# Three fp32r passes for four heads' sums, and a reordered run-up to the branch products, in an eight-core decoder layer

## The chip, the cores and the metric
One Trainium2 chip, eight cores. All run the same program, each for its own 64 of the 512 tokens, with no exchange between them. The metric is the device time of one execution in microseconds (us), that of the slowest core; the time of a kernel is the median of its runs.

## What is computed
A hybrid decoder layer (512 tokens, width 1024): `h` is the normed input; `h @ w_in` gives eight parts. One branch is an RG-LRU, the other HGRN2 with eight heads; both are gated, multiplied by `w_branch_a` and `w_branch_b`, mixed, multiplied by `w_out` and added to `x`; a gated FFN with a causal convolution follows.

```python
h = rmsnorm(x, norm_pre_mix)
xa, ga, q, fz, vi, og, gate_a, gate_b = jnp.split(h @ w_in, split_idx, axis=-1)
ya = rg_lru(causal_dwconv(xa, conv_a_w, conv_a_b), ...) * gelu(ga)
ob = hgrn2(q, fz, vi, lb)
yb = headnorm(ob) * hg_norm_g * silu(og)
mix = sigmoid(gate_a) * (ya @ w_branch_a) + sigmoid(gate_b) * (yb @ w_branch_b)
x = x + rmsnorm(mix @ w_out, norm_post_mix)
up = causal_dwconv(rmsnorm(x, norm_pre_ffn) @ w_up, conv_f_w, conv_f_b)
u_gate, u_val = jnp.split(up, 2, axis=-1)
x = x + rmsnorm((gelu(u_gate) * u_val) @ w_down, norm_post_ffn)
```

## The kernel before, in words
Weights come in tiles of 1 MB (128 partitions x 2048 floats), in the order of the list `LOAD`, all asked for by SyncE (SP) one after the other; each waits until the buffer that it goes to is free (lines 468 to 483). Buffers are a ring of 8, and others that lie over memory no longer used (`JOIN`, line 109). `tile_done` counts the tiles that TensorE has used up, so TensorE must use them in the order of the list `TILES`.

What every token of the window needs (`fz`, `xa`, and `v` of heads 0, 1, 2 and 7) is made with operands split in a high and a low part of type fp32r, in three passes: high by high, low by high, high by low (`over_tokens`, lines 1359 to 1374). What only the core's own 64 tokens and 2 before them (`M` = 66) need is made in fp32: `own_rounds` (64 tokens, line 1272) and `halo_rounds` (the tokens before, line 1282).

The heads are done in eight steps j. In a step TensorE makes `fz`, then the LRU gates of the head before (`gate`, line 1410), then `xa`, then products that fill in (`SLOTS`, line 41), then the scores `pre_p` in bank 4 (`attend`, line 1423). VectorE makes the decays (`decays`), the convolution (`conv`, line 1010, four steps over `xa`'s bank), the low part of its result (`xc_split`), the recurrence of the head before (`recur`, line 1034), and brings the scores to memory (`state`, line 1068). ScalarE makes sigmoids, logarithms and roots of the LRU (`gates`, `logs`, `root`, lines 652 to 677), with a table load between the functions of the two kinds.

Heads 0, 1, 2 and 7 (`DIRECT`) multiply scores by `v` (`outputs`, line 1436). Heads 3 to 6 (`JOINT`) have no `v`: their scores are kept in `a_joint` (4 token blocks x 4 heads x 66 tokens) and multiplied by `h` itself, over tokens: `h_summed(k)`, line 1453, k = 0 to 7, one for each 128 channels of `h`: four fp32 matmuls of 264 columns into bank 2 or 3. ScalarE copies each sum to `h_sum` (`h_sum_copy`, line 713), and `joint_outputs` (line 1462) multiplies `h_sum` by the weights `v1`: 32 fp32 matmuls of 66 columns.

The end of the heads is written out by hand. TensorE (lines 1508 to 1550): sums 0 to 3, attend(7), gate(7), sums 4 to 7, outputs(7), joint outputs; then the branch products `za` (of `ya`) and `zb` (of `yb`), each with a first half of the channels (`zaa`, `zba`) and a second (`zab`, `zbb`); then the turning of `mix` (`turn_own`, line 1549), `w_out`, and the FFN. ScalarE (lines 785 to 812): h_sum_copy(0), `xc_hi` of head 7, a table load, copies 1 to 3, gates(7), copy 4, logs(7), copies 5 and 6, root(7), copy 7, and the outputs' norms. VectorE (lines 1095 to 1122), for j = 7: decays, clamp(6), log_diff(6), conv(7), xc_split(7), recur(6), state(7); then head 7's own clamp, log_diff, recur and `yb`.

After the joint outputs SP asks for four weight tiles (`up0a` to `up1b`) and then loads the residual `x` and gains again, in 18 transfers (lines 501 to 520; two more at line 523); VectorE first uses them at line 1155.

Of the kernel before, what the change touches and what calls it, by code (L numbers as in the profile page):

```python
# [12 lines left out]
P = 128  # L13
D = 1024
# [26 lines left out]
SLOTS = [["gaa", "gab"], ["oga"], ["ogb"], ["gAa"], ["gAb"], ["gBa"], ["gBb"], ["v1"]]  # L41
# [23 lines left out]
for _f in ("zaa", "zba", "zab", "zbb", "outa", "outb"):  # L65
    TILES += pair(_f)
# [20 lines left out]
def n_split(n):  # L87
# [19 lines left out]
R_V, R_PART0, R_PART0_TOO, R_PART1, R_PART1_TOO, R_H, R_H2, R_H3, R_H4, R_LRU, R_LRU_TOO = range(RING, RING + 11)  # L107
MORE_RING = RING + 11
JOIN = {R_V: "v1b", R_PART0: f"P{HEADS - 2}", R_PART0_TOO: f"P{HEADS - 2}", R_PART1: f"P{HEADS - 1}",
        R_PART1_TOO: f"P{HEADS - 1}", R_H: "v1b", R_H2: "v1b", R_H3: f"P{HEADS - 1}", R_H4: f"P{HEADS - 1}", R_LRU: "za1a", R_LRU_TOO: "za1a"}  # L110
# [44 lines left out]
def layer(nc, x, mask_in, wts, par, lru, gains, out):  # L155
    ctx = ExitStack()
    with ctx:
# [66 lines left out]
        res, res_end = over(off_v + WT * 4)  # L224
        x_own = res("x_own", [P, HALF])
        x_halo = res("x_halo", [P, QUART])
        g_post = res("g_post", [P, HALF + QUART])
        g_pref = res("g_pref", [P, HALF + QUART])
        g_postf = res("g_postf", [P, HALF])
        assert res_end[0] <= top[0]  # L230

# [29 lines left out]
        a_pre = new("a_pre", [P, NT, M])  # L261
        a_joint = new("a_joint", [P, NT, len(JOINT), M])
# [19 lines left out]
        lru_w = at("lru_w", [P, HEADS, 2, P], F32, off_l)  # L282
        early, _ = over(off_xc)
# [13 lines left out]
        assert tail_end[0] <= top[0]  # L297

        w_raw.append(at(f"w_raw{R_V}", [P, WT], F32, off_v))
# [15 lines left out]
        h_acc = [bank[b][:, 0:JW] for b in (B_OWN, B_HALO)]  # L315
# [47 lines left out]
        att_ready = sem("att_ready")  # L363
        h_sum_done = sem("h_sum_done")
# [101 lines left out]
        @block.sync  # L466
        def _(sp):
            def tile(n):

                slot, m = RAW_SLOT[n], RAW_PRIOR[n]  # L470
                if m in SPLIT:
                    sp.wait_ge(lo_ready, n_split(m + 1))
                elif m >= 0:
                    sp.wait_ge(tile_done, m + 1)
                elif slot in (R_V, R_H, R_H2):
                    sp.wait_ge(tile_done, TILE["v1b"] + 1)
                elif slot in (R_PART0, R_PART0_TOO):
                    sp.wait_ge(tile_done, TILE[f"P{HEADS - 2}"] + 1)
                elif slot in (R_PART1, R_PART1_TOO, R_H3, R_H4):
# [24 lines left out]

            def by_quarters(dst, src, done):
                for q in range(4):
                    sp.dma_start(dst[Q * q:Q * q + Q, :], src(Q, QUART * q, QUART)).then_inc(done, 16)

            def gain(g):
                return lambda n, c, w: gains[g:g + 1, c:c + w].to_broadcast([n, w])  # L510

            for n in LOAD[4:]:
                if n == TILE["up2a"]:

                    sp.wait_ge(tile_done, TILE["v1b"] + 1)
                    by_halves(x_own, lambda n, c, w: x[PRE + HALO:T, c:c + w], x_again)
                    by_quarters(x_halo, lambda n, c, w: x[PRE:PRE + Q, c:c + w], x_again)
# [69 lines left out]
        def _(act):  # L587
# [124 lines left out]

            def h_sum_copy(k):
                act.wait_ge(h_sum_done, k + 1)
                A(h_sum[:, k, :, :].rearrange("p a b -> p (a b)"), h_acc[k % 2], ACT.Copy).then_inc(h_sum_read, 1)
# [21 lines left out]
            for j in range(HEADS):  # L737
# [47 lines left out]
                if j == HEADS - 1:  # L785
                    h_sum_copy(0)

# [8 lines left out]
            h_sum_copy(1)  # L796
# [87 lines left out]
        def _(dve):  # L884
# [197 lines left out]

            def yb_make(i0, i1, exp):
# [11 lines left out]
            for j in range(HEADS):  # L1095
# [9 lines left out]
                if 0 < j < HEADS - 1:  # L1105
                    split_lo(TILE[f"P{j + 1}"])
                conv(j)
# [7 lines left out]
                state(j)  # L1115
# [37 lines left out]
            dve.wait_ge(x_again, 6 * 16)  # L1153
            dve.wait_ge(g_late_landed, 12 * 16)
# [58 lines left out]
            dve.wait_ge(g_postf_landed, 2 * 16)  # L1213
# [9 lines left out]
        def _(pe):  # L1223
# [212 lines left out]
            def outputs(j):  # L1436
                pe.wait_ge(att_ready, j + 1)
                pe.wait_ge(pre_ready, j + 1)
                i = DIRECT.index(j)
                pe.wait_ge(own_read, READ["v0.3"])  # L1440
                if i:
                    pe.wait_ge(o_read, i)
                for t in range(NT):
                    ins = MM(o_p, v_tm[:, i, t, :], a_pre[:, t, :], start=t == 0, stop=t == NT - 1)
                ins.then_inc(o_done, 1)
# [7 lines left out]
            def h_summed(k):  # L1453

                if k >= 2:
                    pe.wait_ge(h_sum_read, k - 1)
                for t in range(NT):
                    ins = MM(h_acc[k % 2], h_tok[:, t, P * k:P * k + P], a_joint[:, t, :, :].rearrange("p a m -> p (a m)"),  # L1458
                             start=t == 0, stop=t == NT - 1)
                ins.then_inc(h_sum_done, 1)  # L1460

            def joint_outputs(tiles):

                landed(tiles)
                pe.wait_ge(sg_ready, HEADS)
                pe.wait_ge(h_sum_read, KD)
                for i in range(len(JOINT)):
                    for k in range(KD):
                        c = HALF * (k % KT) + P * i
                        ins = MM(o_joint[:, M * i:M * i + M], w_raw[RAW_SLOT[tiles[k // KT]]][:, c:c + P], h_sum[:, k, i, :],  # L1470
                                 start=k == 0, stop=k == KD - 1)
                ins.then_inc(tile_done, 2)
# [34 lines left out]

            pe.wait_ge(own_read, READ["gB~"])
# [12 lines left out]
            zaa, zab, zba, zbb = (tiles_of(w, h) for w in ("za", "zb") for h in "ab")  # L1521
            za_halo, zb_halo = bank[3][:, 0:QUART], bank[3][:, QUART:2 * QUART]
            landed(zaa)
            pe.wait_ge(ya_ready, KT)
            own_rounds(zaa, ya, 0, bank[2], True, False)
            summed(KT - 1)
            halo_rounds(zaa, ya, 0, za_halo, True, False).then_inc(tile_done, 2)
            joint_summed()
            landed(zba)
# [3 lines left out]
            halo_rounds(zba, yb, 0, zb_halo, False, False).then_inc(tile_done, 2)  # L1533
            landed(zab)
            pe.wait_ge(ya_ready, HEADS - 1)
            own_rounds(zab, ya, KT, bank[2], False, False, range(KT - 1))
            halo_rounds(zab, ya, KT, za_halo, False, False, range(KT - 1))
            pe.wait_ge(ya_ready, HEADS)
            own_rounds(zab, ya, KT, bank[2], False, True, [KT - 1]).then_inc(za_own, 1)
# [3 lines left out]
            halo_rounds(zab, ya, KT, za_halo, False, True, [KT - 1]).then_inc(tile_done, 2)  # L1543
# [3 lines left out]
            pe.wait_ge(pre_ready, HEADS)  # L1547
            pe.wait_ge(att_ready, HEADS)
# [196 lines left out]
```

## Time and profile before

| | us |
|---|---|
| median of 3 runs (lowest, highest) | 360.04 (359.34, 361.11) |
| the profiled execution, its own time | 358.46 |
| span of its slowest core, core 2 | 356.6 |
| spans of the eight cores | 355.6 to 356.6 |
| mean granted TensorE clock of the cores | 0.995 to 0.999 |

The span runs from the first to the last instruction of a core; 1.9 us of the execution lie around it. PE is TensorE's matmul, PEld its weight load, DVE is VectorE, ACT is ScalarE, SPq is SyncE issuing transfers. An fp32 matmul stands in the trace as two records, each with a weight load; an fp32r matmul as one. Where records of a group overlap, the timeline's duration runs to the end of the last, while the chain of waits counts each from the end of the one before.

### The profile page before, as it was taken

The numbers are of one execution on the slowest core, as the hardware profiler recorded it, in microseconds if no ns is written. First come the engines' busy times: TensorE is split into PE (matmuls) and PEld (weight loads), VectorE is DVE, ScalarE is ACT, GpSimd is POOL, SyncE is SP. The second block draws the span as 40 slices with busy tenths as digits, with TensorE's granted clock in tenths as the row PEclk, the third lists the DMA queues.
The fourth block names the chain that finished last, engine by engine and source line by source line (L and its number), as shares of the span: only waits on it lengthen the run. The fifth ranks groups of instructions, "written<-read, shape, count | busy, mean of one in ns | idle before, by whom it ended". The sixth has DMA issues, their size and how long they took to land.

```text
span 356.6 us, 6815 instructions; the slowest of 8 cores (355.6 to 356.6 us)
## 1 busy us (share of the span) xinstructions
PE 346.2 (97%) x2847; PEld 209.8 (59%) x2847; DVE 175.1 (49%) x371; ACT 140.5 (39%) x242; POOL 43.5 (12%) x81
## 2 busy tenths in 40 slices
PE   6999999999999999999999999999999999999993
PEld 3678467377685857677685878844343544336331
DVE  1774734306859574876858771301431255423701
ACT  3553611037483644657463556220011432223211
POOL 2001003007041140505041211000000000000000
PEclk9999999999999999999999999999999999999997
DMA  7999999587473709173553999059999999999971
GB/s 214 312 320 288 343 322 298 190 230 244 131 223 118 237 11 274 73 229 127 190 164 115 285 341 319 4 157 300 291 352 344 324 339 351 312 329 339 344 282 29
DMA packets 13505, 86.43 MB, mean 242 GB/s; under 512 B 1697, under 2 KB 2209, under 8 KB 3490
## 3 DMA queue, kind: packets, MB, share of 16 engines
q1 hardware_dynamic: 13474, 86.00, 74.9%
q8 instruction: 22, 0.36, 0.4%
q14 instruction: 9, 0.07, 0.1%
HBM read 85.73 MB, written 0.26 MB: 241 GB/s over the span
## 4 chain that ended last, share of the span: by engine, by line
PE 88%; DMA 4%; ACT 3%; DVE 3%; issue 1%; SPq 0%; ACTq 0%
PE bank L1277 26%; PE bank L1287 13%; PE bank L1369 8%; PE bank L1373 8%; PE bank L1370 8%; PE bank L1658 5%; DMA w_raw<-weights_dram 4%; PE bank L1470 2%; PE bank L1266 2%; PE bank L1431 2%; PE bank L1458 2%; PE bank L1262 2%; PE bank L1261 2%; PE bank L1381 1%; PE bank L1419 1%; PE bank L1640 1%
## 5 line engine op out<-in xcount | busy, mean ns | idle before, releaser
L1369 PE MATMUL bank<-h_hi,w_hi 128*128 128x512 f32 x128 | 51.8, 405 | 0.0
L1370 PE MATMUL bank<-h_lo,w_hi 128*128 128x512 f32 x128 | 50.4, 394 | 0.0
L1277 PE MATMUL bank<-w_raw,g_f 128*32 128x512 f32 x320 | 36.3, 594 | 0.0
L1277 PE MATMUL bank<-w_raw,h_own 128*32 128x512 f32 x320 | 36.0, 595 | 0.0
L1373 PE MATMUL bank<-h_hi,w_lo 128*128 128x512 f32 x128 | 32.4, 395 | 0.0
L1369 PEld LDWEIGHTS bank<-h_hi,w_hi 128*128 128x128 f32 x128 | 24.1, 188 | 6.3 <-issue 0.4
L1373 PEld LDWEIGHTS bank<-h_hi,w_lo 128*128 128x128 f32 x128 | 24.1, 188 | 5.7
L1370 PEld LDWEIGHTS bank<-h_lo,w_hi 128*128 128x128 f32 x128 | 24.1, 188 | 5.1
L1017 DVE SCALAR_TENSOR_TENSOR xc<-bank,pv,xc 128x512 f32<-128x512 f32 (+3 forms) x32 | 23.9, 747 | 2.7 <-PE bank L1373 1.9
L889 DVE TENSOR_TENSOR w_lo<-w_raw,w_hi 128x2048 fp32r<-128x2048 f32 x10 | 22.9, 2285 | 3.5 <-ACT w_hi L596 3.5
L570 POOL TENSOR_TENSOR k_t<-k_t,f_t 128x445 f32<-128x445 f32 x8 | 8.1, 1007 | 133.9 <-DVE f_t L997 133.9
L1186 DVE TENSOR_SCALAR u_c<-bank,pv 128x64 f32<-128x64 f32 x22 | 6.5, 337 | 33.0 <-ACT u_c L855 33.0
L1277 PEld LDWEIGHTS bank<-w_raw,h_own 128*32 128x32 f32 x320 | 9.6, 110 | 21.2 <-issue 21.0
L1277 PEld LDWEIGHTS bank<-w_raw,g_f 128*32 128x32 f32 x320 | 9.8, 110 | 18.8 <-issue 17.9
L992 DVE TENSOR_SCALAR f_t<-k_t,hc 128x512 f32<-128x512 f32 x8 | 3.9, 487 | 33.6 <-ACT k_t L756 33.6
L596 ACT ACTIVATE w_hi<-w_raw 128x2048 fp32r<-128x2048 f32 x9 | 17.2, 1916 | 5.5 <-DMA w_raw<-weights_dram 5.4
L1658 PE MATMUL bank<-w_raw,yf 128*64 128x512 f32 x88 | 19.3, 595 | 0.0
L791 ACT ACTIVATE xc_hi<-xc 128x512 fp32r<-128x512 f32 x8 | 5.0, 630 | 35.3 <-DVE xc L1017 35.3
L1287 PE MATMUL bank<-w_raw,h_own 128*32 128x256 f32 x320 | 18.7, 379 | 0.0
L1287 PE MATMUL bank<-w_raw,g_f 128*32 128x256 f32 x320 | 18.2, 379 | 0.0
L1195 DVE SCALAR_TENSOR_TENSOR u_c<-bank,pv,u_c 128x64 f32<-128x64 f32 x88 | 17.8, 274 | 0.0
L1287 PEld LDWEIGHTS bank<-w_raw,h_own 128*32 128x32 f32 x320 | 10.4, 110 | 10.3 <-issue 4.8
(233 smaller groups left out, 544.4 us busy)
## 6 DMA issues: line engine op xcount, KB each, us to landing
w_raw<-weights_dram SPq DMA_DIRECT2D x77, 1024.0 KB, 15.6
x_in<-x_dram SPq DMA_DIRECT2D x4, 512.0 KB, 11.7
lru_w<-lru_w_dram SPq DMA_DIRECT2D x1, 1024.0 KB, 21.3
valid<-there_dram SPq DMA_DIRECT2D x1, 256.0 KB, 23.5
x_own<-x_dram SPq DMA_DIRECT2D x2, 128.0 KB, 15.0
g_post<-gains_dram SPq DMA_DIRECT2D x2, 128.0 KB, 13.0
g_pref<-gains_dram SPq DMA_DIRECT2D x2, 128.0 KB, 11.2
g_postf<-gains_dram SPq DMA_DIRECT2D x2, 128.0 KB, 27.2
```

What stands on the lines that cost most here:

```text
L570: G.tensor_tensor(k_t[:, 0:PRE - 1], k_t[:, 0:PRE - 1], dec[:, 1:PRE], ALU.mult).then_inc(kd_ready, 1)
L596: A(w_hi[PART_SLOT[n]][:, :], w_raw[RAW_SLOT[n]][:, :], ACT.Copy).then_inc(hi_ready, 1)
L889: V.tensor_tensor(w_lo[PART_SLOT[n]][:, :], w_raw[RAW_SLOT[n]][:, :], w_hi[PART_SLOT[n]][:, :].bitcast(F32), ALU.subtract).then_inc(lo_rea ...
L1017: V.scalar_tensor_tensor(out=xc[j % 2][:, step:T], in0=bank[B_XA][:, 0:T - step], scalar=pcol(j, LRU_TAPS - 1 - step), in1=xc[j % 2][:, st ...
L1195: V.scalar_tensor_tensor(out=uc[:, v, :], in0=src[:, t:t + OWN], scalar=col(pv, O_FFN + FPB * (4 * g + v) + t), in1=uc[:, v, :], op0=ALU.m ...
L1261: MM(psum, xh, part_of(w_hi, n, k), start=first, stop=False)
L1277: ins = MM(acc[Q * q:Q * q + Q, :], x[:, k0 + k, t:t + Q], w_raw[RAW_SLOT[tiles[q // 2]]][:, HALF * k:HALF * k + HALF], start=first and k ...
L1287: ins = MM(acc[Q * q:Q * q + Q, :], x[:, k0 + k, 0:Q], w_raw[RAW_SLOT[tiles[q // 2]]][:, c:c + QUART], start=first and k == 0, stop=last a ...
L1369: MM(psum, part_of(w_hi, k), h_hi[:, k, :], start=k == 0, stop=False)
L1370: MM(psum, part_of(w_hi, k), h_lo[:, k, :], start=False, stop=False)
L1373: ins = MM(psum, part_of(w_lo, k), h_hi[:, k, :], start=False, stop=k == KD - 1)
L1658: ins = MM(bank[2][OWN * b:OWN * b + OWN, :], yf[:, kb, :], w_raw[RAW_SLOT[n]][:, HALF * (2 * b + k):HALF * (2 * b + k) + HALF], start=kb ...
```

## The change
The eight sums `h_summed` are made in three passes of fp32r: `a_joint` and `h_tok` are split into high parts (`tokens_hi`, ScalarE, five copies) and low parts (`tokens_lo`, VectorE, five subtractions), behind the last `xa`, as the high parts lie over `h_hi` and `h_lo`. The sums go to banks 0, 4 and 5 in turn instead of 2 and 3. In TensorE's order `za`'s first half stands ahead of attend(7) and sum 0; sums 1 to 7 wait for state(7), which moves ahead of conv(7) on VectorE; copies 0 and 1 both stand ahead of `xc_hi` on ScalarE. outputs(7) waits for six copies. summed(3) stands inside `joint_outputs`. `zb`'s own rounds of both halves stand ahead of its halo rounds. The residual and the late gains move to the memory of the LRU's work tiles and of `v_tm`, so their load waits for `ya_ready`, and they come in 7 transfers instead of 20. The tiles of `zaa` are asked for where those of `v1` were, `v1` behind them; `up0a` and `up1a` go to the buffers over the LRU's weights.

```diff
-SLOTS = [["gaa", "gab"], ["oga"], ["ogb"], ["gAa"], ["gAb"], ["gBa"], ["gBb"], ["v1"]]
+SLOTS = [["gaa", "gab"], ["oga"], ["ogb"], ["gAa"], ["gAb"], ["gBa"], ["gBb"], ["zaa", "v1"]]
...
-for _f in ("zaa", "zba", "zab", "zbb", "outa", "outb"):
+for _f in ("zab", "zba", "zbb", "outa", "outb"):
...
+        a_lo = at("a_lo", [P, NT, JW], F32R, off_a)
+        a_hi = at("a_hi", [P, NT, JW], F32R, off_h + size([P, KD, JW]))
+        h_tok_lo = at("h_tok_lo", [P, NT, D], F32R, off_v)
+        h_tok_hi = at("h_tok_hi", [P, NT, D], F32R, off_h + 2 * WT * 4)
...
-        h_acc = [bank[b][:, 0:JW] for b in (B_OWN, B_HALO)]
+        h_acc = [bank[b][:, 0:JW] for b in (B_FZ, B_KT, B_S)]
...
             def by_halves(dst, src, done):
-                for c in range(2):
-                    sp.dma_start(dst[OWN * c:OWN * c + OWN, own_of], src(OWN, HALF * c, HALF)).then_inc(done, 16)
+                sp.dma_start(dst[:, own_of], src(2, OWN, HALF)).then_inc(done, 16)
...
+                    sp.wait_ge(ya_ready, HEADS)
                     sp.wait_ge(tile_done, TILE["v1b"] + 1)
...
+            def tokens_hi():
+
+                act.wait_ge(att_ready, HEADS - 1)
+                act.wait_ge(pre_ready, HEADS - 1)
+                act.wait_ge(tile_done, LAST_P + 1)
+                A(a_hi[:, :, :], a_joint[:, :, :, :].rearrange("p t a m -> p t (a m)"), ACT.Copy).then_inc(a_hi_ready, 1)
+                for c in range(4):
+                    part = (slice(None), slice(None), slice(QUART * c, QUART * c + QUART))
+                    A(h_tok_hi[part], h_tok[part], ACT.Copy).then_inc(tok_hi_ready, 1)
...
                 if j == HEADS - 1:
+                    tokens_hi()
                     h_sum_copy(0)
+                    h_sum_copy(1)
...
-            h_sum_copy(1)
             h_sum_copy(2)
...
+            def tokens_lo():
+
+                dve.wait_ge(a_hi_ready, 1)
+                V.tensor_tensor(a_lo[:, :, :], a_joint[:, :, :, :].rearrange("p t a m -> p t (a m)"),
+                                a_hi[:, :, :].bitcast(F32), ALU.subtract).then_inc(a_lo_ready, 1)
+                for c in range(4):
+                    part = (slice(None), slice(None), slice(QUART * c, QUART * c + QUART))
+                    dve.wait_ge(tok_hi_ready, c + 1)
+                    V.tensor_tensor(h_tok_lo[part], h_tok[part], h_tok_hi[part].bitcast(F32), ALU.subtract)\
+                        .then_inc(tok_lo_ready, 1)
...
+                if j == HEADS - 1:
+                    tokens_lo()
+                    state(j)
                 conv(j)
...
-                state(j)
+                if j < HEADS - 1:
+                    state(j)
...
             def h_summed(k):
 
-                if k >= 2:
-                    pe.wait_ge(h_sum_read, k - 1)
+                if k >= 3:
+                    pe.wait_ge(h_sum_read, k - 2)
+                if k % 2 == 0:
+                    pe.wait_ge(tok_lo_ready, k // 2 + 1)
+                acc, chans = h_acc[k % 3], slice(P * k, P * k + P)
                 for t in range(NT):
-                    ins = MM(h_acc[k % 2], h_tok[:, t, P * k:P * k + P], a_joint[:, t, :, :].rearrange("p a m -> p (a m)"),
-                             start=t == 0, stop=t == NT - 1)
+                    MM(acc, h_tok_hi[:, t, chans], a_hi[:, t, :], start=t == 0, stop=False)
+                    MM(acc, h_tok_hi[:, t, chans], a_lo[:, t, :], start=False, stop=False)
+                for t in range(NT):
+                    ins = MM(acc, h_tok_lo[:, t, chans], a_hi[:, t, :], start=False, stop=t == NT - 1)
                 ins.then_inc(h_sum_done, 1)
...
-            pe.wait_ge(pre_ready, HEADS - 1)
-            pe.wait_ge(att_ready, HEADS - 1)
-            for k in range(KT):
+            own_rounds(zaa, ya, 0, bank[2], True, False)
+            halo_rounds(zaa, ya, 0, za_halo, True, False).then_inc(tile_done, 2)
+            attend(HEADS - 1)
+            pe.wait_ge(sg_ready, HEADS)
+            pe.wait_ge(o_read, KT - 1)
+            pe.wait_ge(a_lo_ready, 1)
+            h_summed(0)
+            pe.wait_ge(pre_ready, HEADS)
+            pe.wait_ge(att_ready, HEADS)
+            for k in range(1, KT):
                 h_summed(k)
-            attend(HEADS - 1)
             pe.wait_ge(conv_step, LRU_TAPS * HEADS)
             gate(HEADS - 1)
             for k in range(KT, KD):
...
             joint_outputs([TILE["v1a"], TILE["v1b"]])
...
+            own_rounds(zab, ya, KT, bank[2], False, True).then_inc(za_own, 1)
             joint_summed()
+            halo_rounds(zab, ya, KT, za_halo, False, True).then_inc(tile_done, 2)
             landed(zba)
             pe.wait_ge(o_read, O_ALL)
             pe.wait_ge(yb_ready, KT)
             own_rounds(zba, yb, 0, bank[0], True, False)
...
             own_rounds(zbb, yb, KT, bank[0], False, True).then_inc(zb_own, 1)
-            halo_rounds(zab, ya, KT, za_halo, False, True, [KT - 1]).then_inc(tile_done, 2)
+            halo_rounds(zba, yb, 0, zb_halo, False, False).then_inc(tile_done, 2)
             halo_rounds(zbb, yb, KT, zb_halo, False, False, range(KT - 1))
```

## Rows read from the trace of the kernel before

**Rows 1.** The page: busy us, share of the span and instructions of each engine.
```profile
PE 346.2 (97%) x2847; PEld 209.8 (59%) x2847; DVE 175.1 (49%) x371; ACT 140.5 (39%) x242; POOL 43.5 (12%) x81
```
**Rows 2.** Stages: length, busy us (instructions) by engine; granted clock, transfers' share, GB/s.
```profile
206.99:226.31 19.32, 18.30 (x90) 15.12 (x88) 10.03 (x15) 11.19 (x19) 1.27 (x1) 1.00 0.81 272
...
233.62:255.24 21.62, 21.62 (x254) 8.34 (x255) 3.90 (x10) 2.18 (x6) 0.00 (x0) 1.00 0.90 255
```
**Rows 3.** Timeline of TensorE: start us, us, instruction, records [idle before, released by].
```profile
206.99 5.50 PE L1458 MATMUL bank<-a_joint,x_in 128*128 128x264 f32 x24
213.01 2.05 PE L1458 MATMUL bank<-a_joint,x_in 128*128 128x264 f32 x8 [0.51 <-ACT h_sum L715]
...
223.58 2.05 PE L1458 MATMUL bank<-a_joint,x_in 128*128 128x264 f32 x8 [0.51 <-ACT h_sum L715]
```
**Rows 4.** The chain that ended last: start us, us, line and records.
```profile
198.31 1.87 PE bank L1373 x8
...
226.47 7.15 PE bank L1470 x64
233.62 3.57 PE bank L1277 x32
...
237.55 1.86 PE bank L1287 x32
```
**Rows 5.** Weight loads by line: busy us, mean ns of one.
```profile
L1373 PEld LDWEIGHTS bank<-h_hi,w_lo 128*128 128x128 f32 x128 | 24.1, 188 | 5.7
...
L1470 PEld LDWEIGHTS bank<-h_sum,w_raw 128*128 128x128 f32 x64 | 7.2, 192 | 0.0
```
**Rows 6.** Timeline of ScalarE.
```profile
207.61 0.63 ACT L677 ACTIVATE l_th<-l_th 128x512 f32<-128x512 f32 x1 [0.76 <-DVE l_th L1032]
...
210.62 0.63 ACT L791 ACTIVATE xc_hi<-xc 128x512 fp32r<-128x512 f32 x1 [1.26 <-DVE xc L1017]
...
217.08 0.69 ACT L656 ACTIVATE l_r<-bank,pv 128x512 f32<-128x512 f32 x1 [1.60 <-PE bank L1421]
...
219.96 1.28 ACT L801 ACT_TABLE_LOAD   x1
...
223.16 0.65 ACT L715 ACTIVATE h_sum<-bank 128x264 f32<-128x264 f32 x2
```
**Rows 7.** The wide copies and subtractions by line: busy us, mean ns of one.
```profile
L596 ACT ACTIVATE w_hi<-w_raw 128x2048 fp32r<-128x2048 f32 x9 | 17.2, 1916 | 5.5 <-DMA w_raw<-weights_dram 5.4
...
L889 DVE TENSOR_TENSOR w_lo<-w_raw,w_hi 128x2048 fp32r<-128x2048 f32 x10 | 22.9, 2285 | 3.5 <-ACT w_hi L596 3.5
```
**Rows 8.** Timeline of VectorE.
```profile
207.49 3.10 DVE L1017 SCALAR_TENSOR_TENSOR xc<-bank,pv,xc 128x512 f32<-128x512 f32 x4
211.28 0.69 DVE L1023 TENSOR_TENSOR xc_lo<-xc,xc_hi 128x512 fp32r<-128x512 f32 x1 [0.69 <-ACT xc_hi L791]
...
212.61 1.23 DVE L1041 TENSOR_TENSOR_SCAN l<-l_r,l_i 128x512 f32<-128x512 f32 x1
...
216.19 0.37 DVE L1078 COPY a_pre<-bank 128x198 f32<-128x198 f32 x1 [2.09 <-PE bank L1433]
```
**Rows 9.** Transfers on SP's queue; the residual's first use; the last weight tile; its products (chain).
```profile
236.89 1.21 SPq L503 DMA_DIRECT2D x_own<-x_dram  x2
...
248.60 5.74 SPq L483 DMA_DIRECT2D w_raw<-weights_dram  x8
...
260.37 0.68 DVE L1155 TENSOR_TENSOR h<-x_own,g_pref 128x512 f32<-128x512 f32 x1
...
L483 SPq DMA_DIRECT2D w_raw<-weights_dram x1: 3068/3068/3068, 313.7 to 313.7; - x1
...
DMA to landing us min/median/max: 34.0/34.0/34.0
...
335.18 15.63 PE bank L1658 x72
```

More of the change, by code:

```diff
@@ L103 @@
 GELU_S = 0.7978845608028654
[L107 to L110, printed above, removed]
+R_V, R_V2, R_PART0, R_PART0_TOO, R_PART1, R_PART1_TOO, R_H, R_H2, R_H3, R_H4, R_LRU, R_LRU_TOO = range(RING, RING + 12)
+MORE_RING = RING + 12
+JOIN = {R_V: "v1a", R_V2: "v1a", R_PART0: f"P{HEADS - 2}", R_PART0_TOO: f"P{HEADS - 2}", R_PART1: f"P{HEADS - 1}",
+        R_PART1_TOO: f"P{HEADS - 1}", R_H: "v1b", R_H2: "v1b", R_H3: "v1a", R_H4: "v1a", R_LRU: "za1a", R_LRU_TOO: "za1a"}
 def free_after(n):
@@ L223, in layer @@
         junk = at("junk", [P, D], F32, off_vt)
[L224 to L230, printed above, removed]
         h_own = new("h_own", [P, KD, M])
@@ L261, in layer @@
         a_pre = new("a_pre", [P, NT, M])
+        off_a = top[0]
         a_joint = new("a_joint", [P, NT, len(JOINT), M])
@@ L282, in layer @@
         lru_w = at("lru_w", [P, HEADS, 2, P], F32, off_l)
+        res, res_end = over(off_l)
+        x_own = res("x_own", [P, HALF])
+        x_halo = res("x_halo", [P, QUART])
+        g_post = res("g_post", [P, HALF + QUART])
+        g_postf = res("g_postf", [P, HALF])
+        assert res_end[0] <= top[0]
+        g_pref = at("g_pref", [P, HALF + QUART], F32, off_vt)
         early, _ = over(off_xc)
@@ L296, in layer @@
         junk_t = tail("junk_t", [P, HALF + QUART])
-        assert tail_end[0] <= top[0]
-        w_raw.append(at(f"w_raw{R_V}", [P, WT], F32, off_v))
+        assert tail_end[0] <= off_l
+        for s in range(2):
+            w_raw.append(at(f"w_raw{R_V + s}", [P, WT], F32, off_v + WT * 4 * s))
         for s in range(2 * PARTS):
@@ L363, in layer @@
         att_ready = sem("att_ready")
+        a_hi_ready = sem("a_hi_ready")
+        a_lo_ready = sem("a_lo_ready")
+        tok_hi_ready = sem("tok_hi_ready")
+        tok_lo_ready = sem("tok_lo_ready")
         h_sum_done = sem("h_sum_done")
@@ L474, in tile @@
                     sp.wait_ge(tile_done, m + 1)
-                elif slot in (R_V, R_H, R_H2):
+                elif slot in (R_V, R_V2, R_H3, R_H4):
+                    sp.wait_ge(h_sum_done, KD)
+                elif slot in (R_H, R_H2):
                     sp.wait_ge(tile_done, TILE["v1b"] + 1)
@@ L501, in by_halves, with tokens @@
             def by_halves(dst, src, done):
-                for c in range(2):
-                    sp.dma_start(dst[OWN * c:OWN * c + OWN, own_of], src(OWN, HALF * c, HALF)).then_inc(done, 16)
+                sp.dma_start(dst[:, own_of], src(2, OWN, HALF)).then_inc(done, 16)
             def by_quarters(dst, src, done):
-                for q in range(4):
-                    sp.dma_start(dst[Q * q:Q * q + Q, :], src(Q, QUART * q, QUART)).then_inc(done, 16)
+                sp.dma_start(dst, src(4, Q, QUART)).then_inc(done, 16)
             def gain(g):
-                return lambda n, c, w: gains[g:g + 1, c:c + w].to_broadcast([n, w])
+                return lambda c, n, w: gains[g:g + 1, 0:c * w].rearrange("o (c w) -> c o w", c=c).to_broadcast([c, n, w])
+            def tokens(t0):
+                return lambda c, n, w: x[t0:t0 + n, :].rearrange("n (c w) -> c n w", c=c)
             for n in LOAD[4:]:
                 if n == TILE["up2a"]:
+                    sp.wait_ge(ya_ready, HEADS)
                     sp.wait_ge(tile_done, TILE["v1b"] + 1)
-                    by_halves(x_own, lambda n, c, w: x[PRE + HALO:T, c:c + w], x_again)
-                    by_quarters(x_halo, lambda n, c, w: x[PRE:PRE + Q, c:c + w], x_again)
+                    by_halves(x_own, tokens(PRE + HALO), x_again)
+                    by_quarters(x_halo[:, :], tokens(PRE), x_again)
                     for g, t in ((G_POST, g_post), (G_PREF, g_pref)):
@@ L1212, in _ @@
             gated(N_UPG - 1)
-            dve.wait_ge(g_postf_landed, 2 * 16)
+            dve.wait_ge(g_postf_landed, 16)
             dve.wait_ge(d_squared, 1)
@@ L1442, in outputs @@
                     pe.wait_ge(o_read, i)
+                if j == HEADS - 1:
+                    pe.wait_ge(h_sum_read, 6)
                 for t in range(NT):
@@ L1471, in joint_outputs @@
                                  start=k == 0, stop=k == KD - 1)
+                    if i == 1:
+                        summed(KT - 1)
                 ins.then_inc(tile_done, 2)
@@ L1506, in _ @@
                     attend(j)
+            zaa, zab, zba, zbb = (tiles_of(w, h) for w in ("za", "zb") for h in "ab")
+            za_halo, zb_halo = bank[3][:, 0:QUART], bank[3][:, QUART:2 * QUART]
+            landed(zaa)
+            pe.wait_ge(ya_ready, KT)
             pe.wait_ge(own_read, READ["gB~"])
-            pe.wait_ge(pre_ready, HEADS - 1)
-            pe.wait_ge(att_ready, HEADS - 1)
-            for k in range(KT):
+            own_rounds(zaa, ya, 0, bank[2], True, False)
[8 more added lines that the diff above has]
+            for k in range(1, KT):
                 h_summed(k)
-            attend(HEADS - 1)
             pe.wait_ge(conv_step, LRU_TAPS * HEADS)
@@ L1519, in _ @@
             joint_outputs([TILE["v1a"], TILE["v1b"]])
[L1521 to L1527, printed above, removed]
+            landed(zab)
+            pe.wait_ge(ya_ready, HEADS)
+            own_rounds(zab, ya, KT, bank[2], False, True).then_inc(za_own, 1)
             joint_summed()
+            halo_rounds(zab, ya, KT, za_halo, False, True).then_inc(tile_done, 2)
             landed(zba)
@@ L1532, in _ @@
             own_rounds(zba, yb, 0, bank[0], True, False)
[L1533 to L1539, printed above, removed]
             landed(zbb)
```

11 lines of the change are left out of this document (4 added, 7 removed).

## Prediction
> **What bounds the kernel now.** I read the busy shares first: TensorE is busy for 97% of the span [rows 1], so a change counts by what it does to TensorE's queue: columns taken off it, or waits put on it. The second view cuts the span into stages. From the last `xa` product (ends at 206.99) to the start of the joint outputs (226.31) TensorE works 18.30 of 19.32 us; from the joint outputs' end (233.62) to the turning of `mix` (255.24) it works all 21.62 us, both at granted clock 1.00, the 2.4 GHz level [rows 2]. Third, TensorE's own timeline: the 1.02 us of idle time are two waits of 0.51 us for ScalarE's copy of `h_sum`, and the 64 records of the eight `h_summed` sums fill most of the rest [rows 3]. So nothing off TensorE bounds this stage today; VectorE and ScalarE have slack there, 10.03 and 11.19 of 19.32 us busy [rows 2]. The question is whether what the change puts on those two still fits.
>
> **The fp32r sums.** Now each `h_summed` is 4 fp32 matmuls, 8 records, 2.05 us [rows 3]; eight are 16.4 us by that row, or 14.7 by the gapless 5.50 us of 24 records. After it is 12 fp32r matmuls of 264 columns, 96 in all. No row shows an fp32r matmul that short. Nearest: 8 fp32r matmuls of 512 columns take 1.87 us, 0.234 each; 264/512 of that is 0.121. Below, the narrowest row with a full 128x128 load per record gives 7.15/64 = 0.112 [rows 4]. Above, a weight load is shown as 188 ns [rows 5]; if loads could not follow each other faster, each matmul takes 0.188. I take 0.121: the joint outputs' loads are shown as 192 ns and yet follow each other every 112 ns, so that duration is latency, not rate. A sum is then 1.45 us (1.34 to 2.26) and all eight 11.6 (10.8 to 18.0).
> By the Trainium skill ("TensorE: Matmul & The Clock Gate", section on LDWEIGHTS) a load takes its columns over 1.2 GHz, 107 ns for 128 whatever the contraction. By that, as an estimate, the columns bind and the sums take some 10.8 us; by the 188 ns of the row, 18.0. The joint outputs' 112 ns side with the page, for fp32 weights; no run here shows it for fp32r.
>
> **What is new on ScalarE.** `tokens_hi` stands behind root(6), which ends at 207.61 + 0.63 = 208.24, and `xa` is done by then. One copy of 1056 columns and four of 1024: between 0.63 us for 512 [rows 6] and 1.916 for 2048 [rows 7] that is 1.09 and 1.06. So `a_hi` is ready at 209.3 and the four parts of `h_tok_hi` at 210.4, 211.5, 212.5, 213.6.
>
> **What is new on VectorE, and this is the path.** `tokens_lo` waits for `a_hi` and then subtracts 1056 columns and four times 1024. Between 0.69 for 512 [rows 8] and 2.285 for 2048 [rows 7]: 1.26 and four times 1.23 with the gap, so 209.35 to 215.65. Behind it on VectorE's queue stand state(7), conv(7), xc_split(7) and recur(6). state(7), a copy of 0.37 and a predicated one that I put at 0.25 for its third of the columns, is done at 216.3; conv(7), which ran at 207.49, now runs 216.3 to 219.4 (3.10).
> TensorE meanwhile: za's first half at 206.99 takes 3.57 + 1.86 = 5.43 [rows 4], to 212.4; its tiles are asked for where `v1`'s were, so they have landed. attend(7) takes 1.1 (from the sum before it, which ended at 213.01 + 2.05 = 215.06, to VectorE's read at 216.19) [rows 3, 8], to 213.6; h_summed(0) to 215.0. h_summed(1) may not start before state(7), as its bank is that of the scores: **a new stall of 1.3 us**. From 216.35 three sums last to 220.7. gate(7) wants `xc_lo`: xc_hi 219.4 to 220.05, xc_lo to 220.75. Stall under 0.1 (0.4 with matmuls at 0.112).
> The rest hangs on ScalarE. recur(6) ended 2.56 us after xc_split began [rows 8], now at 222.7; gates(7) waits for it and takes three times 0.69, to 224.8; copy(4) 0.4; table load and logs as from 219.96 to the next copies at 223.16, 3.2, to 228.4; copies 5 and 6 take 0.65, to 229.05, beside VectorE's log_diff; root 0.63, 229.2 to 229.85; copy(7) 0.4, to 230.25 [rows 6]. outputs(7) now waits for copy 5, and the joint outputs for copy 7: they start at 230.3 where they started at 226.31. With gate(7) as six fp32r matmuls of 0.234, 1.4, and outputs(7) at 0.84 (225.63 to 226.47) [rows 3, 4], TensorE's own work would end near 228.8, so **some 1.5 us of waiting are ScalarE's**, and the time of an fp32r matmul does not matter up to about 0.135.
>
> **What is given back.** The joint outputs take the same 7.31. From their end to the turning of `mix` 21.62 us remain less za's first half, 5.43: 16.19. The product summed(3) moves from one side to the other and cancels. zb's own rounds now have 56 halo records between them and the turn instead of 32, 3.3 us instead of 1.86 by the row of 32 [rows 4], so VectorE's gating of `mix` stays covered: I cost it at nothing. Sum: 226.31 to 255.24 was 28.93; now 28.93 − 5.43 = 23.50 from 230.3, so the turn comes at 253.8 instead of 255.24: −1.4. For the steps from engine to engine, 0.03 each (xc_hi's end at 211.25 to 211.28) [rows 6, 8] and partly counted already, I give 0.1 back: **−1.3 us**. After the turn nothing differs on TensorE.
>
> **The transfers.** 20 residual and gain transfers become 7 (18 become 6 here, two become one later); SP spends 236.89 to 248.60, 11.7 us, on the 18 ahead of the next weight tile, 0.65 each [rows 9]; the six that take their place need about 4. They start some 4 us later, behind the joint outputs' end at 237.6, so issue ends near 243 and the next weights leave 5 us sooner than at 248.60. The residual is first used at 260.37 [rows 9], 17 us after that, and two weight tiles fewer (`up0a`, `up1a`, now asked for after gate(7)) stand ahead of it in the queue. Cost: nothing; it would show only if it landed over 16 us after its issue. The last weight tile matters more: asked for at 313.7 it lands 34.0 later, at 347.7, and its eight matmul records, the last of 72 that end at 350.8, start near 349.1 [rows 9]: slack 1.4 us, the size of my gain. As two tiles move into the idle time of the transfers ahead of the joint outputs' end, I take the stream as 2 to 3 us earlier too, and the slack as kept.
>
> **Against which time.** The profiled execution took 358.46 us (span 356.6); minus 1.3 is 357.2. The median of the runs shown, 360.04, is 1.6 higher, with runs from 359.34 to 361.11; the forecast on that scale is **358.7**.
>
> **Rivals.**
> *The loads bind the fp32r sums (slower).* Place: h_summed 1 to 7. At 0.188 a sum is 2.26: three from 216.35 end at 223.1, gate(7) at 224.5, four more at 233.6, copy(7) at 234.0; the joint outputs start there, 3.7 us past my forecast: +2.4, 362.4. It decides from where they start past 231.6: sums of about 1.9, 0.16 per matmul. For: 188 ns is what every load row shows. Against: the 112 ns rows. 0.07.
> *VectorE's queue is not in the way (faster).* If the subtractions ran beside state(7) in time or at twice the rate, TensorE alone would set the stage: 5.43 + 1.1 + 11.6 + 1.4 + 0.84 = 20.4, joint outputs at 227.4, 2.9 earlier still, −4.2: 355.8. For: all the new waits hang on one queue. Against: state(7) stands behind all five on one queue, and the rows have subtractions of this kind at 1.04 ns a column at both sizes. 0.07.
> *The gain is lost later or the path is a little longer.* The tail's loads stay where they are, and the last tile's slack of 1.4 is eaten; or copies and subtractions over four pieces cost 0.2 more each, 1 us on the path. Then −0.3 to +0.5: 359.7 to 360.5. For: that slack is real and small. Against: SP's shorter batch. 0.14.
> *Forecast*, 0.72: −0.5 to −2.0 for 0.6 us either way on the path's terms, six of them interpolated.
>
> **How the numbers follow.** About 0.5%, 1.8 us, is what a measurement of this kernel can tell from no change. My forecast lies inside that. Of its 0.72, 0.17 are over 1.8 with the spread of runs; with the faster rival 0.24. Slower: the loads 0.07 and 0.02 of the third. Same: 0.67. The range leaves out the two outer rivals: from −2.6 to +1.2, 357.4 to 361.2.
>
> **What would show it.** Right: `L1458`'s successor spaced near 0.12 us; a stall of about 1.3 us on TensorE ended by VectorE's scores; conv(7) near 216 instead of 207.5; joint outputs starting near 230.3, after a copy of `h_sum`; the turn of `mix` some 1.3 us earlier; no wait for weights in the last 100 us. Wrong: fp32r matmuls spaced near 0.19; joint outputs ahead of 229 or behind 232; a wait of the down products for their tiles.

## The result, and the profile after

The changed kernel takes 388.75 us (median of 4 runs, 388.29 to 394.47) where the kernel before, beside it, takes 360.18 (359.34 to 361.11): a ratio of 1.078, 95% interval 1.074 to 1.081, so 28 us slower. The forecast was 358.7, in a range from 357.4 to 361.2. In some runs one die or single cores show a lower granted clock whatever the kernel; the ratios leave those runs out, so ratios are quoted, and medians only where no run was disturbed.

The profiled execution took 388.72 us, and its cores differ as those of before do not: 368.8 to 387.0 us. The rows are of core 4, the slowest. First the page: busy times, then rows of the span in 40 slices of 9.7 us.

```profile
PE 350.1 (90%) x2879; PEld 211.7 (55%) x2879; DVE 180.1 (47%) x376; ACT 144.9 (37%) x247; POOL 46.1 (12%) x81
...
PE   7899999999999999999999999994099994999973
...
PEclk9999999999999999999999999999569998999999
DMA  7999999492827182909099982519965999999301
```

TensorE was busy for 97% of the span [rows 1] and is so for 90%: there is a hole from 261 to 281 us (the digits 4 and 0) and a smaller one at 319 to 329 (4), and the granted clock is near half, the 1.2 GHz level, for most of 271 to 290 (PEclk 5 and 6). Ahead of the first hole, at 252 to 261, stands a slice with transfers at 1 tenth. Neither hole lies in the part for which the sum was made. That part, on TensorE's timeline:

```profile
205.64 2.03 PE L1412 MATMUL bank<-h_hi,w_lo 128*128 128x512 f32 x8
207.60 3.64 PE L1316 MATMUL bank<-w_raw,ga_fm 128*32 128x512 f32 x32
...
214.19 0.39 PE L1502 MATMUL bank<-a_hi,h_tok_hi 128*128 128x264 f32 x1
...
216.12 0.36 PE L1502 MATMUL bank<-a_hi,h_tok_hi 128*128 128x264 f32 x1 [0.19 <-DVE a_pre L1105]
...
217.66 0.28 PE L1502 MATMUL bank<-a_hi,h_tok_hi 128*128 128x264 f32 x1
...
219.12 0.28 PE L1502 MATMUL bank<-a_hi,h_tok_hi 128*128 128x264 f32 x1
...
229.60 3.76 PE L1515 MATMUL bank<-h_sum,w_raw 128*128 128x66 f32 x32 [0.31 <-ACT h_sum L738]
...
253.05 0.47 PE L1420 MATMUL bank<-ident,mix_t 64*128 64x64 f32 x8
```

A sum of 12 fp32r matmuls takes 219.12 − 217.66 = 1.46 us, 0.122 each (2.05 us before [rows 3]). The joint outputs start 22.00 us after the last `xa`, and `mix` is turned 45.45 us after it, where before it was 255.24 − 206.99 = 48.25 [rows 2, 3]: **2.8 us gained**. The loss begins where the residual is first used. TensorE's two longest waits, and then its waits for `up` and `down` weights in all (by line: busy, mean ns of one, idle time before):

```profile
281.27 0.70 PE L1420 MATMUL bank<-ident,h 64*128 64x64 f32 x8 [15.67 <-DVE h L1204]
...
325.22 5.20 PE L1316 MATMUL bank<-w_raw,g_f 128*32 128x512 f32 x32 [5.44 <-DMA w_raw<-weights_dram]
```

```profile
L1316 PE MATMUL bank<-w_raw,g_f 128*32 128x512 f32 x320 | 40.1, 645 | 7.2 <-DMA w_raw<-weights_dram 7.2
...
L1703 PE MATMUL bank<-w_raw,yf 128*64 128x512 f32 x88 | 20.9, 602 | 3.1 <-DMA w_raw<-weights_dram 3.1
```

One wait of 15.67 us for `h`, the first sum with the residual and its gain, then 7.2 us for `up` tiles and 3.1 for `down` tiles. The chain of waits says what `h` waited for, a gain and not the residual itself:

```profile
238.83 3.21 SPq L516
...
242.08 4.08 SPq L513
...
246.20 3.93 SPq L516
...
250.18 2.54 SPq L513
...
252.75 24.74 DMA g_pref<-gains_dram
...
277.59 0.69 DVE h L1194
...
303.39 40.26 DMA w_raw<-weights_dram
...
352.07 27.04 DMA w_raw<-weights_dram
```

The first of the six merged transfers is issued in 0.68 us (238.11); each of the five behind it holds SyncE for 2.5 to 4.1 us, where one of the 18 took 0.65 [rows 9]. The residual has landed 15.6 us after that first issue; the sixth transfer, a gain, lands 24.7 us after it was begun, 39.4 after the first. The weights asked for behind them are on the chain for the rest of the kernel. What the transfers did from 246 to 261 us stands in the transfers' view of that stretch (packets and rate; the same view of the kernel before reads 1551 packets, 4.74 MB, 316 GB/s):

```profile
DMA packets 648, 1.05 MB, mean 70 GB/s; under 512 B 30, under 2 KB 350, under 8 KB 633
...
q1 hardware_dynamic: 646, 1.01, 18.6%
```

18.6% of 16 engines is, on average, the time of three; that of the other thirteen went unused for 15 us, in a stretch in which the kernel before moves 316 GB/s. Until 256.88 SyncE was held at the issues and could not ask for weights; from then on it asked for them, yet the rate stayed at 44 to 98 GB/s up to 261.

### The profile page after: what moved, and what is told of

Read it like the earlier page. It is cut to its first block, busy times and chain, and to the rows that moved or that the text cites. A ratio compares the mean times of both kernels' runs of the same rounds, so it can differ in the third digit from the quotient of the medians.

```text
span 387.0 us, 6881 instructions; the slowest of 8 cores (368.8 to 387.0 us)
## 1 busy us (share of the span) xinstructions
PE 350.1 (90%) x2879; PEld 211.7 (55%) x2879; DVE 180.1 (47%) x376; ACT 144.9 (37%) x247; POOL 46.1 (12%) x81
## 4 chain that ended last, share of the span: by engine, by line
PE 55%; DMA 27%; SPq 6%; DVE 6%; ACT 3%; issue 1%; DVEq 0%; ACTq 0%
DMA w_raw<-weights_dram 21%; PE bank L1316 12%; PE bank L1408 8%; PE bank L1412 7%; PE bank L1409 7%; DMA g_pref<-gains_dram 6%; PE bank L1326 6%; SPq L494 2%; PE bank L1515 2%; SPq L513 2%; SPq L516 2%; PE bank L1305 2%; PE bank L1470 1%; PE bank L1300 1%; PE bank L1301 1%
## 5 line engine op out<-in xcount | busy, mean ns | idle before, releaser
L1316 PE MATMUL bank<-w_raw,g_f 128*32 128x512 f32 x320 | 40.1, 645 | 7.2 <-DMA w_raw<-weights_dram 7.2
L1316 PE MATMUL bank<-w_raw,h_own 128*32 128x512 f32 x320 | 36.0, 595 | 0.0
L1316 PEld LDWEIGHTS bank<-w_raw,g_f 128*32 128x32 f32 x320 | 10.9, 118 | 29.0 <-issue 28.6
L1703 PE MATMUL bank<-w_raw,yf 128*64 128x512 f32 x88 | 20.9, 602 | 3.1 <-DMA w_raw<-weights_dram 3.1
L1316 PEld LDWEIGHTS bank<-w_raw,h_own 128*32 128x32 f32 x320 | 9.6, 110 | 21.2 <-issue 21.0
L579 POOL TENSOR_SCALAR xc<-valid,pv 128x512 f32<-128x512 f32 x8 | 15.5, 1941 | 28.9 <-DMA valid<-there_dram 28.9
```

What stands on the lines that cost most here:

```text
L579: G.tensor_scalar(xc[j % 2][:, :], valid[:, :], pcol(j, C_B), None, ALU.mult).then_inc(bias_ready, 1)
L1316: ins = MM(acc[Q * q:Q * q + Q, :], x[:, k0 + k, t:t + Q], w_raw[RAW_SLOT[tiles[q // 2]]][:, HALF * k:HALF * k + HALF], start=first and k ...
L1703: ins = MM(bank[2][OWN * b:OWN * b + OWN, :], yf[:, kb, :], w_raw[RAW_SLOT[n]][:, HALF * (2 * b + k):HALF * (2 * b + k) + HALF], start=kb ...
```

## The experiments

Theory A: a merged transfer, whose pattern on the memory side begins with a dimension of 2 or 4, runs on that many of the 16 DMA engines; everything behind it is late. Rivals: the residual's new place and wait (B), the clock or the new waits on the path (C), a large transfer that is slow in itself (D).

**e1: the change with 20 transfers again.** Places, waits and order stay as changed.

```diff
-                sp.dma_start(dst[:, own_of], src(2, OWN, HALF)).then_inc(done, 16)
+                for c in range(2):
+                    sp.dma_start(dst[OWN * c:OWN * c + OWN, own_of], src(OWN, HALF * c, HALF)).then_inc(done, 16)
```

> The changed kernel with its residual and gains in 20 transfers again (2 for each set of halves, 4 for each set of quarters); memory, order and waits stay as changed. Theory A (a merged transfer runs on a few of the 16 DMA engines, and the weights queued behind it wait for these): all of the loss goes, and the gain of the rest shows; the turn of mix stood 45.45 us after the last xa in the changed kernel (207.60 to 253.05) where it stood 48.25 (206.99 to 255.24), so 2.8 us under the kernel before, 357 to 358. Rival B (the residual comes late because it now waits for ya and the joint outputs): it stays above 375. Rival C (TensorE's clock falls for the new waits and short passes, whatever the transfers): 362 to 375, with a granted clock below 0.99 around 215 to 235.

Measured: ratio 0.991 (0.988 to 0.994), 3.2 us faster than before. B and C fall: with the same places, waits, passes and order the loss is gone. In the profiled execution the last early gain lands 13 to 16 us after the first issue, on every core.

**e2: the kernel before with only its transfers merged** (the reverse of the diff above, in the old place).

> The kernel before with nothing changed but the residual and gains in 7 transfers, each with an outermost count of 2 or 4. Theory A: nearly the whole loss, 378 to 392, with the transfers' share down near 0.2 for over 10 us and TensorE waiting for the residual near 260 to 280. Rivals B and C: 360, as the old place and the old sums are kept.

Measured: 393.77 us (two runs), ratio 1.093 (1.089 to 1.098). The merging alone costs 33.6 us, a little over the range expected, and more than the whole change does.

**e3, e4: the two batches apart.** e3 merges only the late gain (`g_postf`), e4 only the six early transfers. The edit of e4, against the change:

```diff
-                    by_halves(g_postf, gain(G_POSTF), g_postf_landed)
+                    for c in range(2):
+                        sp.dma_start(g_postf[OWN * c:OWN * c + OWN, :],
+                                     gains[G_POSTF:G_POSTF + 1, HALF * c:HALF * c + HALF].to_broadcast([OWN, HALF])).then_inc(g_postf_landed, 16)
```

> After the change, but only the late gain (g_postf) still comes in one merged transfer; the 18 early ones are separate again. Base: the kernel with all 20 separate measured 0.991 of before, about 357. Theory A by bytes (the merged transfer puts its 128 rows of 2 KB on two engines, 131 KB each; sixteen engines moved 255 to 272 GB/s, so one moves about 17 GB/s and needs some 7.7 us, and the part of every later weight tile on those two engines comes that much later): +4 to +8, ratio 1.002 to 1.013. Theory A by issue (what costs is only the time for which SyncE is held up at the issue, 2.45 us in the changed kernel's trace): 0 to +2.5, ratio 0.991 to 0.998. Theory of the new place alone: ratio 0.991.

> After the change, but only the six early transfers are merged; the late gain comes in two separate ones again. Theory A by bytes: two engines carry three times 131 KB and three times 32 KB, 0.49 MB each, 29 us at 17 GB/s; less the slack that the weight stream has, +18 to +27 over the kernel with 20 transfers: ratio 1.04 to 1.067. Theory A by issue: SyncE is held up from 238.1 to 256.9, 18.7 us, where 20 transfers took some 11.7: +5 to +9, ratio 1.005 to 1.016. The two doses of this run and of the run with the late one alone should add up to the 1.078 of the changed kernel if both batches act in the same way.

Measured: e3 1.020 (1.016 to 1.024), e4 1.049 (1.047 to 1.050). Over e1 that is 0.0286 and 0.0573, 10.3 and 20.6 us of 359. Their sum, 0.086, is what the changed kernel has over e1: 1.078 − 0.991 = 0.087. The two batches act alike and add. Held issues alone (0 to 2.5 and 5 to 9 us) are refuted as the whole price; the bytes on two engines fit e4 (18 to 27 expected) and are too little for e3 (4 to 8). SyncE's queue shows what that sum left out, first in e3 (core 3), then in e1 (core 4):

```profile
247.10 5.24 SPq L494 DMA_DIRECT2D w_raw<-weights_dram  x8
252.38 0.61 SPq L538 DMA_DIRECT2D g_postf<-gains_dram  x1
253.04 22.52 SPq L494 DMA_DIRECT2D w_raw<-weights_dram  x6
```

```profile
254.90 1.23 SPq L514 DMA_DIRECT2D g_postf<-gains_dram  x2
256.17 15.74 SPq L494 DMA_DIRECT2D w_raw<-weights_dram  x6
```

The merged transfer of 256 KB is itself asked for in 0.61 us, but six weight tiles behind it take SyncE 22.52 us, against 15.74 behind the pair in e1. The first of them makes the difference: in e3 its issue lasts 17.86 us and it lands 41.5 us after it was begun, in e1 0.59 and 29.2. That this hold is the rest of e3's price is read from these two traces; no run tries it by itself.

**e5: 7 transfers from an input laid out by rows.** The host copies the residual and gains (no arithmetic) into `rest`, 128 rows in the order of the partitions.

```diff
-                sp.dma_start(dst[:, own_of], src(2, OWN, HALF)).then_inc(done, 16)
+                sp.dma_start(dst[:, own_of], rest[src, :, own_of]).then_inc(done, 16)
```

> The changed kernel with its 7 transfers of the same sizes, but from an input that holds the residual and the gains as 128 rows, so that the outermost count of each transfer is 128 on both sides. Theory A: as fast as with 20 transfers or up to 1 us faster (SP issues 6 instead of 18), 356 to 358. Rival D (a single larger transfer is itself slow, or its 128 short rows are): above 375. Rival B: above 375.

Measured: ratio 0.990 (0.986 to 0.993); the profiled execution took 356.06 us. D falls: as many transfers of the same size cost nothing. Nor does merging gain anything clear: e5 and e1 lie within each other's intervals. The timeline of its SyncE queue, and the transfers from 246 to 261 us:

```profile
237.78 0.36 SPq L513 DMA_DIRECT2D x_own<-rest_dram  x1
...
241.54 0.49 SPq L516 DMA_DIRECT2D g_pref<-rest_dram  x1
242.07 6.04 SPq L494 DMA_DIRECT2D w_raw<-weights_dram  x8
```

```profile
DMA packets 1366, 4.80 MB, mean 320 GB/s; under 512 B 158, under 2 KB 542, under 8 KB 926
```

The batch is asked for in 4.3 us (237.78 to 242.07), the prediction's "about 4", against 18.8 (238.11 to 256.88) in the changed kernel, and the stream moves 320 GB/s where the changed kernel moved 70.

**e7: e5, with the 2 or 4 written as an outermost dimension.** The same bytes, the same rows.

```diff
-                sp.dma_start(dst[:, own_of], rest[src, :, own_of]).then_inc(done, 16)
+                sp.dma_start(dst[:, own_of], rest[src, :, own_of].rearrange("(c n) w -> c n w", c=2)).then_inc(done, 16)
```

> The kernel with the residual and the gains laid out by rows in the input (7 transfers, ratio 0.990), with the very same bytes from the same places to the same places; only the pattern on the memory side is written with an outermost dimension of 2 or 4, as the changed kernel has it, instead of one dimension of 128 rows. Theory A1 (the outermost count as written sets the number of engines): as the changed kernel, ratio 1.06 to 1.095, and each of these transfers raises its semaphore by 2 or 4 and not by 16. Theory A2 (what counts is how the bytes lie in memory, or the gaps in the changed kernel's pattern): as without the split, ratio 0.985 to 0.994.

Measured: ratio 0.992 (0.990 to 0.994). Theory A as I had worded it (the count as written) falls: groups that follow each other evenly run as one. The trace says where they become one: its records of these transfers carry the same destination sizes as e5's (128, 1), where those of the changed kernel carry (1, 128); which suggests that the pattern was one dimension of rows already when the chip got it.

**e8, e9: groups that can't be read as one.** An unused row behind each group; 2 or 4 groups in e8, 16 groups of 8 rows in e9.

```diff
-                sp.dma_start(dst[:, own_of], rest[src, :, own_of]).then_inc(done, 16)
+                sp.dma_start(dst[:, own_of], rest_h[src, :, 0:P // GROUPS_H, :]).then_inc(done, 16)
```

> The residual and gains laid out by rows in the input, 7 transfers, but with an unused row behind each half (64 rows) and each quarter (32 rows), so that the pattern is 2 or 4 groups that cannot be read as one run of 128 rows. Theory A1b (the number of groups on the outermost dimension, once what is evenly spaced is taken as one, sets the number of engines): as the changed kernel, ratio 1.06 to 1.095, these transfers raise their semaphore by 2 or 4. Theory A3 (what hurt was the source: pieces of rows of x 4 KB apart, and the same gain row read for 64 partitions; rows one behind the other are fast whatever the groups): ratio 0.985 to 0.996.

> As the kernel with the unused rows, but 16 groups of 8 rows with an unused row behind each: the same 7 transfers, the same bytes, as uneven a pattern. Theory A1b: 16 engines, ratio 0.985 to 0.996, semaphores raised by 16. If any broken-up pattern is slow whatever its count: ratio above 1.03. Theory A3: 0.985 to 0.996 as well, so the two runs are to be read together.

Measured: e8 371.72 us, ratio 1.035 (1.032 to 1.039); e9 0.993 (0.992 to 0.994). The pattern is as broken in e9, and only the count of groups differs, and with it their length: the count is the cause of what e8 loses. The transfers of e8 (core 3) and of e9 (core 4) from 246 to 261 us:

```profile
DMA packets 641, 1.05 MB, mean 70 GB/s; under 512 B 22, under 2 KB 342, under 8 KB 626
```

```profile
DMA packets 1355, 4.70 MB, mean 314 GB/s; under 512 B 159, under 2 KB 543, under 8 KB 927
```

The semaphores, by which a transfer tells that it has landed, say the same: in the records, that of `x_own` and `x_halo` is written 8 times in e8 and in the changed kernel and 32 times in e5, e7 and e9. I had expected rises of 2 or 4 in place of 16; the rise is 16 in all of them (VectorE's wait for twice 16 ends), in fewer writes. But e8 loses 13 us where the changed kernel loses 28, so the count is not all of it.

**e10, e11: where the rest comes from.** e8 with all gains, the late one too, read again from their one row, as the change does (e10), or with x read again in pieces 4 KB apart (e11).

```diff
-                        by_halves(t, g, g_late_landed)
+                        by_halves(t, gain(g), g_late_landed)
```

> The kernel with unused rows behind halves and quarters (2 or 4 groups, ratio 1.035), but the gains are read as in the changed kernel: one row of the gains, again for each of 64 or 32 partitions. The number of engines and the bytes are the same. Theory G (what makes the changed kernel lose 28 us where that one loses 13 is the one gain row that few engines read again and again beside the weights): ratio 1.06 to 1.085. Theory X (it is the pieces of x, 4 KB apart): ratio 1.03 to 1.04.

> The kernel with unused rows behind halves and quarters (ratio 1.035), but x is read as in the changed kernel, in pieces of rows 4 KB apart; the gains come from rows one behind the other. Theory G (the one gain row): ratio 1.03 to 1.04. Theory X (the pieces of x): ratio 1.06 to 1.085. If neither run passes 1.05, the difference needs both or is not of the source at all.

Measured: e10 1.075 (1.058 to 1.092, two runs), which is what theory G says and not theory X. For e11 there is no ratio: in each of its runs (381.72 us and up) some cores have a granted clock of 0.94 or less. Its other cores, with a clock of at least 0.95, span 365 to 370 us; such cores span 366 to 374 in e8, but 364 to 386 in e10 and 367 to 391 in the changed kernel. The profiled executions fit that. From the issue of `x_own` to the landing of the last early gain the eight cores need:

| | us, least to most |
|---|---|
| e5, e9 (16 engines, gains from rows) | 12 to 16, 11 to 16 |
| e1 (separate transfers, one gain row) | 13 to 16 |
| e8, e11 (2 or 4 engines, gains from rows) | 28 to 31, 30 to 31 |
| e10, the change, e4 (2 or 4 engines, one gain row) | 30 to 37, 30 to 41, 28 to 41 |
| e2 (the same in the old place) | 38 to 46 |

So the few engines cost some 16 us of landing on every core, and the one gain row, read again and again by them, up to 10 more on some (theory G); in e1 the same row costs nothing of the kind. Against x's pieces (theory X) stand cores and landings, not a clean time of e11, and why the one row is slow for few engines is open. Why e2's are later still is open.

**e6: the order of the change, fp32 sums, 20 transfers.** It leaves out the splits and the three passes.

```diff
-                    MM(acc, h_tok_hi[:, t, chans], a_hi[:, t, :], start=t == 0, stop=False)
-                    MM(acc, h_tok_hi[:, t, chans], a_lo[:, t, :], start=False, stop=False)
...
+                    MM(acc, h_tok[:, t, chans], a_joint[:, t, :, :].rearrange("p a m -> p (a m)"),
+                             start=t == 0, stop=t == NT - 1)
```

> The changed kernel with 20 transfers, and with the eight sums in fp32 as before, without the copies and subtractions; the order, the banks and state(7) ahead of conv(7) stay as changed. Theory P (the sums' cheaper passes are paid back by the copies and subtractions ahead of state(7)): the joint outputs start within 1 us of those of the kernel with fp32r sums, and the time within 1 us of it, 356.5 to 358.5. Rival Q (the passes' 14.7 less 11.7 us count in full): 3 us slower than with fp32r sums, 360 to 361.

Measured: ratio 0.997 (0.995 to 0.999). Order, places and `za`'s first half are worth some 1 us, the three passes the other 0.006, some 2 us, between the two expectations. Of these 2 us the path shows 1.1: in e6 `mix` is turned at 253.62, 46.6 us after the last `xa` (207.03). More of it shows at the end of e6's slowest cores, where the last products wait for their tiles again (core 0 here; 1.9 us on core 2, 0.5 or less on the others; by line: busy, mean ns, idle before); the same group in e5 waits 0.0:

```profile
L1700 PE MATMUL bank<-w_raw,yf 128*64 128x512 f32 x88 | 19.8, 597 | 1.6 <-DMA w_raw<-weights_dram 1.6
```

That later sums free buffers later, as the loads of `up0a` and `up1a` wait for them, would explain it; it was not tried by itself.

## Why the prediction was wrong

**The step that failed is "The transfers".** It priced a transfer by its issue alone (0.65 us), took the merging as six issues for eighteen, and set "Cost: nothing; it would show only if it landed over 16 us after its issue". It named the right test and never asked how many engines a pattern that begins with 2 or 4 would use. The six issues took 18.8 us and not 4, the last gain landed 24.7 us after its own issue, and the merging alone cost 33.6 us (e2). It also has the six start "some 4 us later" than the 18 and be done "near 243", which do not go together; they started 1.2 us later, at 238.11 for 236.89.
In the trace the time of three engines is used, and the step from 2 or 4 groups to 16 (e8 to e9) takes e8's loss away. By the Trainium skill ("DMA: Bandwidth & Descriptors", sections "Why a DMA increments its semaphore by 16 and not by 1" and "Rules for kernel authors") the engines are the largest number up to 16 that divides the slowest dimension of size over 1 on both sides, and the sequencer itself writes the remaining part of the 16 at once; by that x's pair has (1 + 2) + (1 + 4) = 8 writes, and the trace has 8. Another row of "Rules for kernel authors" on that page of the Trainium skill has many small transfers coalesced into one large one; the merging here, to patterns that start with 2 or 4, cost 33.6 us (e2).

**Where the time went.** The changed kernel is best set beside e5, the same program but for the pattern and place that its transfers read. The spans of the slowest cores are 387.0 and 354.3: 32.7 us, the 28 against the kernel before and the gain that was lost with them. TensorE's idle time is 387.0 − 350.1 = 36.9 against 354.3 − 344.3 = 10.0, so 26.9 are waiting, and 15.67 + 7.2 + 3.1 = 26.0 of that are the waits shown. The other 5.8 are busy time: behind the long wait the granted clock is down (0.65 of full speed from 281.3 to 290.0), and L1316's 320 records with `g_f` take 40.1 us where e5's take 36.3. The low clock follows from the waits here: in e5's profiled execution, without them, no core's mean is below 0.995.

**The path ran over the engines forecast, but two of its waits were sized too large.** From the last `xa` to the joint outputs I had 230.3 − 206.99 = 23.3 us; it is 22.0. From there to the turn 23.50; it is 23.45. Of the 1.3 us, 1.0 lie ahead of conv(7), as VectorE's timeline shows:

```profile
209.76 1.26 DVE L1110 TENSOR_TENSOR a_lo<-a_joint,a_hi 128x1056 fp32r<-128x1056 f32 x1 [1.67 <-ACT a_hi L731]
210.93 4.63 DVE L1115 TENSOR_TENSOR h_tok_lo<-x_in,h_tok_hi 128x1024 fp32r<-128x1024 f32 x4
215.48 0.35 DVE L1102 COPY a_pre<-bank 128x198 f32<-128x198 f32 x1
...
215.88 3.09 DVE L1041 SCALAR_TENSOR_TENSOR xc<-bank,pv,xc 128x512 f32<-128x512 f32 x4
```

Five subtractions from 209.76 to 215.48 are 5.7 us (6.3 reckoned), state(7) 0.4 (0.65), and they begin 0.2 earlier against `xa`. So VectorE was done earlier, and as the first sum also ended 0.3 later than reckoned, the stall at the second sum is 0.19 and not 1.3. The durations of the rows overlap (the second begins 0.09 before the first ends), and I had added them as if they did not; my terms, 1.26 and four times 1.23, also make 6.2 and not the 6.3 that I used. ScalarE's waits ahead of outputs(7) and the joint outputs are 0.25 + 0.31 and not 1.5. In return TensorE itself works 21.25 of the 22.00 us, where I had 20.4. The gain that I forecast as 1.3 is 2.8 at the turn, and 3.2 to 3.7 in time once the transfers are mended (e1, e5).

**The rivals.** Loads that bind the fp32r sums: refuted, 0.122 us a matmul (taken: 0.121). A VectorE out of the way: no, conv(7) starts 8.3 us behind the last `xa`, before 0.5 [rows 3, 8], and what starts the joint outputs is a copy of `h_sum`, as forecast. (The 1.04 ns a column that spoke against it is the slope between the two sizes; the rows themselves have 1.35 and 1.12.) A gain lost later: right in kind and far too small, since it had the tail's last tile in view and not the queue ahead of the first sum with the residual. No rival was slower by more than 2.4.

**The versions that beat both** are e5, e7 and e9 with the inputs laid out anew (0.990, 0.992, 0.993 of the kernel before) and e1 with the inputs as they were (0.991); their intervals overlap.

## What to carry to other kernels

Before transfers are merged, look at the pattern that results: where its outermost groups could not be read as one run, 2 or 4 of them left most engines unused and held up everything that was asked for behind them, and 16 did not. A batch whose issues take 11.7 us off the path can cost 31 us on it in the form that looks tidier. And a change of several parts is priced part by part against what it could break, not only what it saves: the part set at nothing cost 31 us beside a gain of 3.

## What the runs showed of the hardware

- A transfer on few engines is issued quickly when no such transfer is ahead of it (0.68 and 0.61 us) and holds the issues behind it: five of 2.5 to 4.1 us in the changed kernel, and 17.86 us at the first weight tile behind one such transfer of 256 KB in e3, where e1 has 0.59.
- One row of memory read for 64 partitions by two engines, and for 32 by four, beside the weight stream lands 28 to 41 us after the batch began, differently on each core; rows one behind the other, read in the same groups, land after 28 to 31. In separate transfers the one row lands after 13 to 16 (e1).
- fp32r matmuls of 264 columns with a weight load each follow each other every 0.122 us, although each load is shown as 188 ns, in the rows before [rows 5] and for these matmuls too.
